# Retention and per-head keys: high and low moving parts side by side in one matmul

**Profile.** How to read it: one execution, slowest core, us unless ns; L and a number is a source line. 1 busy time by engine, 2 the same in 40 slices (tenths; PEclk the granted TensorE clock), 3 DMA queues, 4 the chain that set the end, 5 groups by cost and what they waited for, 6 DMA issues and landing times. The chain is left out here.

```text
span 2526.9 us, 42192 instructions
## 1 busy us (share of the span) xinstructions
PE 2417.5 (96%) x15038; PEld 2150.8 (85%) x15038; DVE 1415.1 (56%) x2555; ACT 1089.3 (43%) x2286; POOL 622.6 (25%) x534
## 2 busy tenths in 40 slices
PE   6999999999999999999997999899999998899998
PEld 6999998788887887888886889789999998789887
DVE  3335544345543455435554999778889886333242
ACT  3223442134431343323334878558888885111111
POOL 0013311124200232003321676722000011323222
PEclk9999999899999999999998999889999999899999
DMA  6678876578776787756765444354334423574651
GB/s 178 196 181 213 221 193 189 171 199 235 215 226 192 191 230 203 208 157 168 194 177 200 158 150 148 76 148 120 86 87 100 107 75 108 159 198 144 164 180 57
DMA packets 495891, 417.01 MB, mean 165 GB/s; under 512 B 56130, under 2 KB 447171, under 8 KB 488515
## 3 DMA queue, kind: packets, MB, share of 16 engines
q1 hardware_dynamic: 475186, 390.98, 55.5%
q10 hardware_dynamic: 18768, 17.04, 2.2%
q0 software_dynamic: 1728, 6.29, 0.7%
HBM read 307.45 MB, written 144.49 MB: 179 GB/s over the span
## 5 line engine op out<-in xcount | busy, mean ns | idle before, releaser
L66 PE MATMUL a_bank<-a_h_hi,a_w_hi 128*128 128x512 f32 (+3 forms) x1680 | 609.7, 363 | 21.6 <-DVE a_w_lo L809 15.7
L68 PE MATMUL a_bank<-a_h_hi,a_w_lo 128*128 128x512 f32 (+3 forms) x1680 | 597.5, 356 | 0.0
L67 PE MATMUL a_bank<-a_h_lo,a_w_hi 128*128 128x512 f32 (+3 forms) x1680 | 596.8, 355 | 0.0
L66 PEld LDWEIGHTS a_bank<-a_h_hi,a_w_hi 128*128 128x128 f32 (+1 forms) x1680 | 316.6, 188 | 68.5 <-DVE a_w_lo L809 20.3
L610 ACT ACTIVATE a_w_hi<-a_w_raw 128x1024 fp32r<-128x1024 f32 x168 | 175.0, 1043 | 438.7 <-PE a_bank L68 277.1
L68 PEld LDWEIGHTS a_bank<-a_h_hi,a_w_lo 128*128 128x128 f32 (+1 forms) x1680 | 315.9, 188 | 44.5
L67 PEld LDWEIGHTS a_bank<-a_h_lo,a_w_hi 128*128 128x128 f32 (+1 forms) x1680 | 316.9, 189 | 38.9
L809 DVE TENSOR_TENSOR a_w_lo<-a_w_raw,a_w_hi 128x1024 fp32r<-128x1024 f32 x168 | 204.4, 1217 | 217.0 <-ACT a_w_hi L610 217.0
L1910 DVE TENSOR_TENSOR t_pt<-t_bank,t_pt 128x512 fp32r<-128x512 f32 (+3 forms) x320 | 188.3, 605 | 27.2 <-ACT t_pt L1848 24.5
L1862 ACT ACTIVATE t_prob<-t_bank,t_nm 128x512 f32<-128x512 f32 (+3 forms) x320 | 195.7, 621 | 15.7 <-DVE t_nm L1927 15.1
L1920 DVE TENSOR_REDUCE t_mx<-t_bank 128x1 f32<-128x512 f32 (+3 forms) x320 | 185.9, 604 | 17.5 <-PE t_bank L68 8.9
(11 more groups left out here) (376 smaller groups left out, 5428.5 us busy)
## 6 DMA issues: line engine op xcount, KB each, us to landing
a_w_raw<-in_w_in SPq DMA_DIRECT2D x164, 512.0 KB, 4.5
between_zT<-a_zo SPq DMA_DIRECT2D x164, 256.0 KB, 3.7
between_LAT<-in_lat_pool SPq DMA_DIRECT2D x256, 128.0 KB, 2.6
p_lat<-between_LAT SPq DMA_DIRECT2D x64, 512.0 KB, 3.2
y_mg<-between_zT SPq DMA_DIRECT2D x112, 128.0 KB, 2.2
a_x<-in_x_prompt SPq DMA_DIRECT2D x16, 512.0 KB, 5.7
m_zt<-between_zT SPq DMA_DIRECT2D x16, 512.0 KB, 4.8
m_zs<-between_zT SPq DMA_DIRECT2D x32, 256.0 KB, 5.8
```

Of the source, the lines that this page charges most:

```text
L66: pe.matmul(out, lh, rh, start=start, stop=False)
L67: pe.matmul(out, lh, rl, start=False, stop=False)
L68: return pe.matmul(out, ll, rh, start=False, stop=stop)
```

**Old kernel.**

| what | value |
|---|---|
| median of 3 runs | 2530.45 us (2529.46 to 2532.29) |
| span of the profiled execution | 2526.9 us |
| TensorE busy | 2417.5 us, 96% |
| VectorE busy | 1415.1 us, 56% |
| ScalarE busy | 1089.3 us, 43% |
| GpSimd busy | 622.6 us, 25% |

**Reference program.**

```python
def retention_chunk(state, q, k, v):
    ...
    a = jnp.einsum('bihd,bjhd->bhij', qf, kf) * decay[None]
    inner = jnp.einsum('bhij,bjhv->bihv', a, vf)
    ...
    cross = jnp.einsum('bihd,bhdv->bihv', qf, state) * q_decay[None, :, :, None]
    ...
    new_state = (jnp.exp(L * lg)[None, :, None, None] * state
                 + jnp.einsum('bjhd,bjhv->bhdv', kf * k_decay[None, :, :, None], vf))
    return new_state, inner + cross

def mla_prompt(q_nope, q_pe, c_kv, k_pe, w_uk, w_uv):
    ...
    k_nope = jnp.einsum('bsc,chn->bshn', c_kv, w_uk)
    v = jnp.einsum('bsc,chv->bshv', c_kv, w_uv)
```

**Change tried.** The stationary operand's high part is multiplied by the moving operand's high and low parts in one matmul of 256 columns, whose output has two halves of 128 columns in PSUM. The stationary low part by the moving high part is a second matmul of 128 columns, added to the second half. VectorE adds the halves. This replaces the three matmuls of the scores, the state update, the retention output and the per-head keys of the prompt tiles; the decode tile keeps its own. Each of these products now takes two banks, which brings new waits of TensorE.

```diff
+def beside(pe, out, lh, ll, r, start, stop):
+
+    pe.matmul(out, lh, r, start=start, stop=False)
+    return pe.matmul(out[:, 1], ll, r[:, 0], start=False, stop=stop)
...
+        def halves_of(k):
+
+            return bk[:, k].rearrange("p (a x t) -> p a x t", a=2, x=2)
...
+            def joined(out, k0, k1):
+                v.tensor_reduce(out[:, 0:2], halves_of(k0).rearrange("p a x t -> p a t x"), AX.X, ALU.add)
+                return v.tensor_reduce(out[:, 2:4], halves_of(k1).rearrange("p a x t -> p a t x"), AX.X, ALU.add)
...
# GpSimd, step 7
+                    done(g_, "knh", e)
+                    g_.tensor_tensor(kn_lo[:], ks, kn_hi[:].bitcast(F32), ALU.subtract).then_inc(S["knl"], 1)
...
# ScalarE, steps 6 and 7
-                    done(a, "o", e)
-                    done(a, "ot", e - 1)
-                    done(a, "on", e - 1)
-                    copy(os[:], grid(B1), "oe")
+                    done(a, "oa", e)
                     done(a, "al", e)
-                    a.activation(osq[:], grid(B1), ACT.Square).then_inc(S["osq"], 1)
+                    a.activation(osq[:], os[:], ACT.Square).then_inc(S["osq"], 1)
...
-                    done(a, "kn", e)
-                    copy(kn_hi[:], grid(B0), "knh")
+                    done(a, "kna", e)
+                    copy(kn_hi[:], ks, "knh")
...
# VectorE, steps 2, 4, 6 and 7
+                        joined(am, B0, B2).then_inc(S["ama"], 1)
+                        done(v, "ama", e)
+                        v.tensor_tensor(am[:], am[:], over_heads(keep[:], RH), ALU.mult).then_inc(S["amk"], 1)
...
-                    v.tensor_tensor(st[:], st[:], grid(B4), ALU.add).then_inc(S["s1"], 1)
-                    done(v, "s1", e)
+                    for x, name in ((0, "s0"), (1, "s1")):
+                        v.tensor_tensor(st[:, 0:2], st[:, 0:2], halves_of(B4)[:, :, x], ALU.add)
+                        v.tensor_tensor(st[:, 2:4], st[:, 2:4], halves_of(B3)[:, :, x], ALU.add).then_inc(S[name], 1)
+                        done(v, name, e)
...
+                    joined(os, B1, B2).then_inc(S["oa"], 1)
...
-                    done(v, "knh", e)
-                    low(kn_lo[:], grid(B0), kn_hi[:], "knl")
+                    done(v, "kn", e)
+                    joined(ks, B0, B3).then_inc(S["kna"], 1)
...
# TensorE, steps 2, 4, 5, 6 and 7
+                    if not sample:
+                        done(p, "qe", e)
...
+                            i = beside(p, halves_of((B0, B2)[h // 2])[:, h % 2], qk_hi[:, RH + h], qk_lo[:, RH + h], qk2[:, :, h], True, True)
...
-                        i = three(p, bk[:, B4, h * RD:(h + 1) * RD], kt_hi[:, h], kt_lo[:, h], v_hi[:, h], v_lo[:, h], True, True)
+                        i = beside(p, halves_of((B4, B3)[h // 2])[:, h % 2], kt_hi[:, h], kt_lo[:, h], v2[:, :, h], True, True)
...
+                    if not sample:
+                        done(p, "amk", e)
+                        done(p, "s1", e)
...
+                    done(p, "qtl", e)
                     for h in range(RH):
-                        out = bk[:, B1, h * RD:(h + 1) * RD]
-                        three(p, out, a_hi[:, h], a_lo[:, h], v_hi[:, h], v_lo[:, h], True, False)
-                        i = three(p, out, qk_hi[:, h], qk_lo[:, h], st_hi[:, h], st_lo[:, h], False, True)
+                        out = halves_of((B1, B2)[h // 2])[:, h % 2]
+                        beside(p, out, a_hi[:, h], a_lo[:, h], v2[:, :, h], True, False)
+                        i = beside(p, out, qk_hi[:, h], qk_lo[:, h], st2[:, :, h], False, True)
...
-                            i = three(p, bk[:, B0, a * P:(a + 1) * P], uk_hi[:, c, a * P:(a + 1) * P], uk_lo[:, c, a * P:(a + 1) * P],
-                                      ct_hi[:, c], ct_lo[:, c], c == 0, c == KC - 1)
+                            d = slice(a * P, (a + 1) * P)
+                            i = beside(p, halves_of((B0, B3)[a // 2])[:, a % 2], uk_hi[:, c, d], uk_lo[:, c, d], ct2[:, :, c], c == 0, c == KC - 1)
```

More of the change, by code:

```diff
@@ L185, in front @@
         zg = sb("m_zg", [P, RH, P])
-        qk_hi, qk_lo = pair("m_qk", [P, 2 * RH, P])
-        v_hi, v_lo = pair("m_v", [P, RH, RD])
+        qk2 = sb("m_qk", [P, 2, 2 * RH, P], F32R)
+        qk_hi, qk_lo = qk2[:, 0], qk2[:, 1]
+        v2 = sb("m_v", [P, 2, RH, RD], F32R)
+        v_hi, v_lo = v2[:, 0], v2[:, 1]
         kt_hi, kt_lo = pair("m_kt", [P, RH, P])
@@ L204, in front @@
         qd_hi, qd_lo = (t[0:QD, 0:NH // 2].rearrange("p a (b t) -> p (a b) t", b=2) for t in (qt_hi, qt_lo))
-        st, (st_hi, st_lo) = sb("m_s", [P, RH, RD]), pair("m_s", [P, RH, RD])
-        ct_hi, ct_lo = pair("m_ct", [P, KC, P])
+        st, st2 = sb("m_s", [P, RH, RD]), sb("m_s2", [P, 2, RH, RD], F32R)
+        st_hi, st_lo = st2[:, 0], st2[:, 1]
+        ct2 = sb("m_ct", [P, 2, KC, P], F32R)
+        ct_hi, ct_lo = ct2[:, 0], ct2[:, 1]
         pe_hi, pe_lo = pair("m_pe", [ROPE, P])
@@ L211, in front @@
         state = [zs[:, 4 * x:4 * x + 4] for x in range(2)]
+        ks = qs[:].rearrange("p h d -> p (h d)")[:, 0:4 * P].rearrange("p (a t) -> p a t", t=P)
         xd = zs[0:NS].rearrange("p a b -> p (a b)")
@@ L214, in front @@
         ukt_raw = zs[:].rearrange("p a b -> p (a b)").rearrange("p (a c) -> p a c", c=KL)
-        ukt_hi, ukt_lo = (t[:].rearrange("p a b -> p (a b)").rearrange("p (a c) -> p a c", c=KL) for t in (qk_hi, qk_lo))
-        qz = [t[:].rearrange("p a (e t) -> p a e t", e=2) for t in (v_hi, v_lo)]
+        ukt_hi, ukt_lo = (t.rearrange("p a b -> p (a b)").rearrange("p (a c) -> p a c", c=KL) for t in (qk_hi, qk_lo))
+        qz = [t.rearrange("p a (e t) -> p a e t", e=2) for t in (v_hi, v_lo)]
         ql = [qt_hi, qt_lo]
@@ L227, in front @@
         names = ("rotc rots rota rotd qkh qkl vt vh vl kt kth ktl at amk ah al o oe osq red hm hr on ot rog roh rol "
-                 "st s1 s2 sh sl csq cg cgh cgl kv csum stats cr cn k1 ke q qe r1 qr qt qth qtl ct cth ctl kn knh knl "
+                 "st s1 s2 sh sl csq cg cgh cgl kv csum stats cr cn k1 ke q qe r1 qr qt qth qtl ct cth ctl kn knh knl ama s0 oa kna "
                  "vv vvh vvl").split()
@@ L238, in front @@
         block = ctx.enter_context(nc.Block())
-        only_prompt = "st s1 s2 sh sl ct cth ctl kn knh knl vv vvh vvl red ot o".split()
+        only_prompt = "st s0 s1 s2 sh sl ct cth ctl kn kna knh knl vv vvh vvl red ot o oa ama".split()
         def done(eng, name, e):
@@ L675, in tile @@
                     done(a, "qt", e - 1)
+                    done(a, "knl", e - 1)
                     for x in range(2):
@@ L894, in tile @@
                         v.wait_ge(sums, 2)
-                    v.tensor_tensor(am[0:w, :, 0:w], grid(B0)[0:w, :, 0:w], over_heads(keep_s[:] if sample else keep[:], RH),
-                                    ALU.mult).then_inc(S["amk"], 1)
+                    if sample:
+                        v.tensor_tensor(am[0:w, :, 0:w], grid(B0)[0:w, :, 0:w], over_heads(keep_s[:], RH), ALU.mult).then_inc(S["amk"], 1)
+                    else:
+                        joined(am, B0, B2).then_inc(S["ama"], 1)
+                        done(v, "ama", e)
+                        v.tensor_tensor(am[:], am[:], over_heads(keep[:], RH), ALU.mult).then_inc(S["amk"], 1)
                 elif k == 3 and not sample:
@@ L920, in tile @@
                 elif k == 6 and not sample:
+                    done(v, "o", e)
+                    done(v, "ot", e - 1)
+                    done(v, "on", e - 1)
+                    joined(os, B1, B2).then_inc(S["oa"], 1)
                     done(v, "osq", e)
@@ L950, in tile @@
                         v.wait_ge(s_own, 1)
-                        done(v, "oe", e)
+                        v.wait_ge(S["oe"], 1)
                         v.tensor_tensor(os[:, :, 0:NS], os[:, :, 0:NS], bk[:, B0, 0:RH * NS].rearrange("p (h t) -> p h t", t=NS),
@@ L1106, in tile @@
                     done(p, "vl", e)
+                    if not sample:
+                        done(p, "qe", e)
                     for h in range(RH):
-                        i = three(p, bk[0:w, B0, h * P:h * P + w], qk_hi[:, RH + h, 0:w], qk_lo[:, RH + h, 0:w], qk_hi[:, h, 0:w],
-                                  qk_lo[:, h, 0:w], True, True)
+                        if sample:
+                            i = three(p, bk[0:w, B0, h * P:h * P + w], qk_hi[:, RH + h, 0:w], qk_lo[:, RH + h, 0:w], qk_hi[:, h, 0:w],
+                                      qk_lo[:, h, 0:w], True, True)
+                        else:
+                            i = beside(p, halves_of((B0, B2)[h // 2])[:, h % 2], qk_hi[:, RH + h], qk_lo[:, RH + h], qk2[:, :, h], True, True)
                     i.then_inc(S["at"], 1)
@@ L1202, in _ @@
                     p.wait_ge(lq_q, 64)
-                    for x in ("knl", "amk", "rog", "osq", "oe"):
+                    for x in ("knl", "amk", "rog", "osq", "oa"):
                         done(p, x, LQ_TILE - 1)
```

**After the run.** New time over old: 1.023, so slower.

The changed kernel takes 2589.05 us (median of 4 runs, 2585.44 to 2593.73) against 2531.37 us of the kernel before in the same sessions: ratio 1.023, 95% interval 1.0214 to 1.0245. It is slower by 58 us, where 2492 us was forecast.

The account below looks back on a forecast made before the run. The prediction took TensorE to set the pace in the first stage, with VectorE's new work hidden. From 2530.45 us it took 40 for shorter products and added 2 for waits: 2492 us, 8 times in 10 between 2486 and 2503.

Parts of the forecast that it names:

- TensorE's gain: First stage, prompt tiles: a triple of matmuls becomes a pair, 0.105 us less each, 384 triples, about 40 us saved.
- VectorE's added work: First stage: joining halves and four half-size state additions add about 4.4 us a tile, some 70 us, hidden behind TensorE.
- the forecast's strongest rival: First stage: strided PSUM joins delay weights' low parts, TensorE stands 48 us, 2538 us; slower by over 0.2%: chance 0.05.
- the other new waits: First stage, besides the output product's wait: a product slot of 2.7 us or more lies between them; no time allowed.
- the output product's wait on the turned queries: First stage: output product waits for the turned queries' low part, 0.1 to 0.2 us a tile, 2 us in all.

**Why the prediction was wrong.**

The main cause of the slowdown: giving the state product a second bank made TensorE wait, before it transposes the queries at step 5, for VectorE's state addition; and that addition stands in VectorE's order behind the low part of the next weights, which hangs on a late weight transfer. The wait is 41.5 us in 12 of 16 tiles of a kernel that took 2589.05 us in place of 2531.37. With the six loads of the next tile issued behind the weight load, and nothing else changed, the wait nearly vanished and the kernel took 2541.34 us; with only the state product put back to three matmuls it took 2545.76.

- **TensorE's gain was right.** Forecast were 40 us from a 256-column matmul costing hardly more than a 128-column one. A pair starts every 0.23 us in place of 0.34 for a triple; at 2.46 us in the tile measured that is 39.4 us over 16 tiles.
- **VectorE's added work was right in size and not the main cause.** Forecast were 70 us, hidden. VectorE's busy time in the first stage rose from 614.9 to 680.1 us. The joins run at 0.68 us for 512 elements, so the forecast's strongest rival, slow strided reads of PSUM that delay the weights' low parts by 48 us in all, did not come true: TensorE's waits for those low parts rose from 15.7 to 26.2 us, for another reason (below). With the same VectorE instructions, the loads issued later and the keys' join moved ahead, the kernel took 2518.82 us.
- **The step that failed** is the sentence that the other new waits have a product slot of 2.7 us or more between them. The sum therefore had 2 us for new waits, all for the output product's wait on the turned queries, which does not appear among TensorE's waits; at step 5 alone they were 41.5 us. The sentence was read from one tile, whose addition ended before the queries' transposition. That was the last tile of a section: no next tile follows at once, so no six loads stand ahead of the weight load, and VectorE, with the weights' low part already made, waited 1.31 us for the state product itself. In the changed kernel the last tile of each section is the one that does not wait. In 9 of the other 12 tiles the addition of the kernel before already began after the transposition, in one by 1.25 us, in another by 3.9; with the wait added to that kernel and nothing else, 11 tiles waited 19.4 us and it took 2548.94 us in place of 2531.33.
- **A second new dependency was not seen.** Joining the keys on VectorE put VectorE ahead of ScalarE's copy of the keys, and the weights' high part stands behind that copy in ScalarE's order. ScalarE idled up to 6.6 us there, against up to 4.0 before. With the join moved ahead of a 2.9 us scaling of the retention output, the kernel took 2560.89 us, and TensorE's waits for the weights' low part (behind the first 150 us) fell from 21.3 to 6.9 us.
- **The clock was lower as well.** Summed over stretches of 10 us of the first stage, the share of the clock not granted times the length was 18.8 us before and 39.2 us after, 20.4 us more. It does not simply follow idle time: the kernel before with the wait alone had 64.5 us of idle time in place of 47.9, and 15.3 us of clock not granted.
- **The sum.** The first stage ended at 1338.0 us before and 1389.3 after, 51.3 us later. Of this, TensorE's shorter products are -39.4, its idle time (47.9 to 112.7 us) is +64.8 and the clock at most +20.4, together +45.8. Of the added idle time the wait at step 5 is 41.5 us, the weights' low parts 10.5, waits for GpSimd's squares 7.3 (why they rose was not tested), and a second new wait, of the scores for ScalarE's copy of the queries, 4.6. The other 5.5 us of the stage, and 5.5 us that the stages behind it took longer in the profiled run without having been changed, stay open.

The Trainium skill, Perfetto Trace Analysis, section Tensor Engine Instruction, says that ScalarE and VectorE work strictly first in, first out. The trace agrees: in one tile VectorE idled 7.29 us ahead of the weights' low part, though the state product was ready for most of that time.

**What to carry to other kernels.**

A new wait on an engine's result is a wait on everything that stands ahead of it in that engine's order, and on what those instructions wait for, down to transfers and the queue that issues them. Before adding one, read when the awaited instruction ends in every kind of tile, those with loads behind them above all: a late instruction that nobody waits for looks harmless in the profile. The engine's busy share (53% here, in the stretch where TensorE waited for it) says nothing on this; the order of its instructions does, and here two changes of order alone, one in SP's issues and one in VectorE's instructions, gave back 70 us.

**What the runs showed of the hardware.**

- A chain of 128-column products with a new stationary part each started every 0.111 us, one of 256 columns every 0.117 us: the second 128 columns cost 0.006 us. A pair of both (0.228 us on average over six) lies between two of the one and two of the other. What sets the 0.111 us no run tested.
- In one tile of the changed kernel TensorE stood still for 5.50 us; the eight transpositions behind it took 1.91 us in place of 1.03 to 1.05 in tiles where the clock did not drop. Granted clock (the number behind the five busy times) around it:

```profile
660.00:670.00 10.00, 7.27 (x38) 5.79 (x36) 1.56 (x5) 2.26 (x5) 3.65 (x2) 1.00 0.95 231
670.00:674.00 4.00, 1.23 (x6) 1.21 (x7) 3.29 (x7) 0.33 (x1) 1.01 (x1) 0.78 0.93 267
674.00:676.00 2.00, 2.00 (x9) 1.69 (x8) 0.17 (x1) 1.28 (x3) 0.00 (x0) 0.59 0.46 110
676.00:680.00 4.00, 4.00 (x27) 3.64 (x26) 3.62 (x5) 1.23 (x2) 0.00 (x0) 1.00 0.82 196
```

  0.78 and 0.59 are stretches partly at 1.2 and partly at 2.4 GHz; from 676 us it is 2.4 again. The same drop stands behind six of the twelve waits at step 5, those of 2.75 to 5.50 us; behind the other six, of 1.46 to 3.67 us, the transpositions ran at 2.4, so the length of the wait alone does not decide it. The Trainium skill, TensorE: Matmul & The Clock Gate, Part 1, describes a clock gate whose throttled state is the default and which activity releases. The rows agree as far as they go: the clock fell behind the 5.50 us without a matmul and was back at 2.4 while TensorE worked without a break from 674 us; which state is the default no run here shows.
- The scaling of the retention output (512 elements) took 2.6 us on average on VectorE, in the changed kernel as it stood, while other instructions of 512 elements took 0.69. In all but 8 of the 128 tiles of the eight kernels profiled here it began while GpSimd was at an instruction, and then it ended 0.55 us after that instruction did. Beside a GpSimd instruction of 2.4 us it took 2.9 us where it began 0.06 us into it, 2.0 us at 0.95 and 1.58 us at 1.37. In the other 8 (the last tiles of the sections with the keys joined first) GpSimd was idle and it took 0.68 us. So this scaling behaves as if it waited for GpSimd's instruction to end; no run changed GpSimd's work alone.
